# Routed experts of a hybrid decoder layer: 45 units of 128 slots for 50, with three experts in two units

## The chip, the cores and the metric

The kernel runs on one core of one Trainium2 chip. The metric is the device time of one execution in microseconds (us). All data are f32 in HBM; the one-hot matrices and index tables are bf16.

## The reference, cut to what matters

One step of a decoder layer for a prompt of 512 rows and 8 sample rows, T = 520 rows of width 1024: adaLN, two groups of attention heads, an output projection, and a mixture of experts, which is the part that the change touches:

```
scores = sigmoid(x @ w_router); biased = scores + e_bias
top 8 of 64 experts in the best 4 of 8 groups; wts = 2.5 * sel / sum(sel)
for each expert e:  a = silu(x @ w_gate[e]) * (x @ w_up[e]);  routed += (a * gate[:, e]) @ w_down[e]
out = routed + shared expert
```

There are 64 experts of width 256. Each row chooses 8, so there are 4160 pairs of row and expert, 65 for each expert in the mean, unevenly spread. An expert's weights are 1024 x 512 (gate and up, 2048 KB) and 256 x 1024 (down, 1024 KB).

## The kernel before, in words

**Ranks and slots.** After routing, the kernel counts the rows of each expert, sorts the experts by count (the first five, FIXED, keep the first ranks) and gives each row its slot within its expert. From there on an expert is its rank p.

**Units.** A unit is one pass over 128 slots, which are the 128 columns of the stationary operand and the 128 partitions of the result. Ranks 0 to 35 (NB = 36) have a unit each, a single. Ranks 36 to 63 share units in pairs, columns 0 to 63 and 64 to 127. `unit_table` makes the order: five singles, then two singles (at times one) and a pair in turn, and four singles (LATE) at the end; 50 units in all.

**One unit j, by engine.** VectorE writes a one-hot matrix of slot against row for each part (`onehot`, L1101). TensorE multiplies it with the table `comb` (`ids`, L725, bf16, 6 columns) and so gets for each slot the row number and the gate; VectorE makes indices of them (`take_ids`, L1119 and L1109 to L1113). GpSimd gathers the 128 rows of h2 (L1498). TensorE transposes them (`turn_rows`, L737), and VectorE (L1158) and ScalarE (L1338) copy them to xT. TensorE does gate and up (`up`, L750: 8 matmuls of 128 x 128 by 512 columns, accumulated over k). ScalarE applies silu (L1345), VectorE multiplies with up and gate (`gated`, L1152). TensorE transposes (`turn_act`, L759; copied at L1355) and does down (`down`, L774: two halves of 512 columns, each the sum of two matmuls). ScalarE (L1361) and VectorE (L1195) copy the result to y, and GpSimd adds its rows to one of two sums in HBM with an indirect DMA (L1502), one for a single and two for a pair. `into` deals the scatters to the two sums in turn. Each waits for the one before on its sum.

**Order.** The order on TensorE is written out: in loop pass j it issues up(j+1), turn_act(j), turn_rows(j+2), ids(j+4), down(j). A pair's matmuls stand inside the k loop: for each k first the one for columns 0 to 63, then the one for columns 64 to 127, each with its own expert's weights as the moving operand.

**Weights.** They go through six buffers (NBUF) in the order LOADS. SyncE issues the load of gate and up as soon as the up of the unit that used the buffer last is done, and that of down after its down (`after`).

**Overflow.** `count_more` compares the counts with the slots at unit 4. If an expert had more rows than slots, all engines would run a fallback loop over 64 experts once more.

Of the kernel before, what the change touches and what calls it, by code (L numbers as in the profile page):

```python
# [14 lines left out]
AX = mybir.AxisListType  # L15
# [4 lines left out]
KC = D // P  # L20
SEQ = 512
QB = SEQ // P
# [114 lines left out]


NB = 36
FIXED = 5  # L140
HALF = SLOTS // 2

LATE = 4


def unit_table():

    single = [(p,) for p in range(NB)]
    pairs = [(p, p + 1) for p in range(NB, NE, 2)]
    units, rest = single[:FIXED], single[FIXED:NB - LATE]  # L150
    for n, two in enumerate(pairs):
        units += rest[len(rest) * n // len(pairs):len(rest) * (n + 1) // len(pairs)] + [two]
    return units + single[NB - LATE:]

# [6 lines left out]
COUNT_AT = 4  # L161
LOADS = [p for places in UNITS for p in places]

NBUF = 6
LOAD = {p: n for n, p in enumerate(LOADS)}
UNIT = {p: j for j, places in enumerate(UNITS) for p in places}


def into(n):

    return n % 2 if n < NE - LATE else 0

# [78 lines left out]
def program(nc, I, O):  # L251
    es = ExitStack()
    with es:
# [51 lines left out]
        def sm(at, shape, parts=P):  # L305
            return view(small, at, shape, parts)
# [181 lines left out]
        gate = sm(652, [AHEAD])  # L488
        over_f = sm(656, [2], 1)
        gidx = [sb(f"gidx{u}", 1, U32) for u in range(AHEAD)]  # L490
# [48 lines left out]
        def landed_sums(a, j):  # L539

            return scattered[a], 16 * (ZEROS + added(a, LOAD[UNITS[j][-1]] + 1))

        def part(n, places):

            return slice(HALF * n, HALF * n + HALF) if len(places) == 2 else slice(0, SLOTS)

# [4 lines left out]
        def tensor_after(pe):  # L551
# [163 lines left out]
            def ids(j):  # L715
                pe.wait_ge(oh_set, j + 1)
                if j >= 1:
                    pe.wait_ge(id_step, j)
                else:
                    pe.wait_ge(tables_moved, 4)  # L720
                for n, p in enumerate(UNITS[j]):
                    of = part(n, UNITS[j])
                    for t in range(TT):
                        n_ = rows_of[t]
                        last = mm(pb[5][of, 0:6], lhsT=oh[0:n_, t, of], rhs=comb[0:n_, t, p, :], start=(t == 0), stop=(t == QB))  # L725
                last.then_inc(id_ready, 1)
# [13 lines left out]
            def up(j):  # L740
                for p in UNITS[j]:
                    pe.wait_ge(*gu_landed(LOAD[p]))
                pe.wait_ge(xTa_set, j + 1)
                pe.wait_ge(xTb_set, j + 1)
                if j >= 2:
                    pe.wait_ge(act_set, j - 1)
                for k in range(KC):
                    for n, p in enumerate(UNITS[j]):
                        of = part(n, UNITS[j])
                        last = mm(pb[j % 2][of, :], lhsT=xT[:, j % 2, k, of], rhs=wgu[LOAD[p] % NBUF][:, k, :],  # L750
                                  start=(k == 0), stop=(k == KC - 1))
                last.then_inc(gu_ready, 1)
# [9 lines left out]
            def down(j):  # L762
                pe.wait_ge(aT_set, j + 1)
                for p in UNITS[j]:
                    pe.wait_ge(*dn_landed(LOAD[p]))
                if j == 0:
                    pe.wait_ge(sy_read, 2 * TT)
                for hh in range(2):
                    if j >= 1:
                        pe.wait_ge(yB_set if hh else yA_set, j)  # L770
                    for c in range(2):
                        for n, p in enumerate(UNITS[j]):
                            of = part(n, UNITS[j])
                            last = mm(pb[6 + hh][of, :], lhsT=aT[:, j % 2, c, of],  # L774
                                      rhs=down_w(LOAD[p] % NBUF, c, hh), start=(c == 0), stop=(c == 1))
                    last.then_inc(y_ready, 1)
# [97 lines left out]
        def vector_after(dve):  # L874
# [203 lines left out]
            def count_more(r):  # L1078

                dve.wait_ge(experts_set, 2)  # L1080
                V.reduce_max(over_f[:, 0:1], cnt[:, 0:NB], AX.X).then_inc(route, 1)
                V.reduce_max(over_f[:, 1:2], cnt[:, NB:NE], AX.X).then_inc(route, 1)
                dve.wait_ge(route, r + 2)
                V.tensor_scalar(over_f[:, 0:1], over_f[:, 1:2], float(SLOTS - HALF), over_f[:, 0:1], ALU.add, ALU.max).then_inc(route, 1)
                dve.wait_ge(route, r + 3)
                V.tensor_scalar(cnt[:, 0:OVER], cst[0:1, C_TILES:C_TILES + OVER], over_f[:, 0:1], None, ALU.is_lt).then_inc(route, 1)
                dve.wait_ge(route, r + 4)
                V.reduce_sum(over_f[:, 1:2], cnt[:, 0:OVER], AX.X).then_inc(route, 1)
                dve.wait_ge(route, r + 5)
                V.tensor_copy(over[0:1, 0:1], over_f[:, 1:2]).then_inc(route_set, 1)  # L1090
                return r + 5

            def onehot(j):

                if j >= 1:
                    dve.wait_ge(id_ready, j)
                for n, p in enumerate(UNITS[j]):
                    wide = HALF if len(UNITS[j]) == 2 else SLOTS
                    for t in range(TT):
                        n_ = rows_of[t]  # L1100
                        last = V.tensor_scalar(oh[0:n_, t, wide * n:wide * n + wide], slotno[0:n_, 0:wide], slot[0:n_, t, p:p + 1],  # L1101
                                               None, ALU.is_equal)
                        if t < QB or n + 1 < len(UNITS[j]):
                            last.then_inc(route, 1)
                last.then_inc(oh_set, 1)
# [69 lines left out]
            for j in range(NU):  # L1175
# [10 lines left out]
                if len(UNITS[j]) == 2:  # L1186
                    V.tensor_copy(sidx2[u][0:HALF, :], gidx1[a][HALF:SLOTS, :]).then_inc(sidx2_set, 1)
                if j + AHEAD < NU:
                    take_ids(j + AHEAD)
                if j == COUNT_AT:  # L1190
                    steps = r + sum(5 * len(places) - 1 for places in UNITS[:j + AHEAD + 1])
                    dve.wait_ge(route, steps)
                    count_more(steps)
# [9 lines left out]
            for n in range(2):  # L1203
                dve.wait_ge(scattered[n], 16 * (ZEROS + added(n, NE)))
            dve.wait_ge(route_set, 1)
# [3 lines left out]
            with dve.If(more > 0):  # L1209

                V.tensor_scalar(slot[:, :, NB:NE], slot[:, :, NB:NE], float(SLOTS - HALF), None, ALU.add).then_inc(m_y, 1)
                with dve.Fori(0, more) as i:

                    dve.wait_ge(m_y, i * (NE + 1) + 1)
                    V.tensor_scalar(slot, slot, -float(SLOTS), None, ALU.add).then_inc(m_y, 1)
                    with dve.Fori(0, NE) as e:
                        j = i * NE + e
                        dve.wait_ge(scattered[0], j * 16 + 16 * (ZEROS + added(0, NE)))
                        dve.wait_ge(m_y, i * (NE + 1) + 2)
                        for t in range(TT):  # L1220
# [152 lines left out]
        def sync_after(sp):  # L1373
# [83 lines left out]
            sp.wait_ge(y_ready, 2 * (NU - LATE) + 2)  # L1457
            sp.wait_ge(scattered[1], 16 * (ZEROS + added(1, NE)))
            for t in range(TT):
# [28 lines left out]
        def pool_after(pool):  # L1488
# [24 lines left out]
            for j in range(NU):  # L1513
                u = j % 2
                if j + AHEAD < NU:
                    ask(j + AHEAD)
                pool.wait_ge(yA_set, j + 1)
                pool.wait_ge(yB_set, j + 1)
                pool.wait_ge(sidx_set, j + 1)
                for n, p in enumerate(UNITS[j]):  # L1520
                    if n:
                        pool.wait_ge(sidx2_set, sum(len(places) - 1 for places in UNITS[:j + 1]))
                    a = into(LOAD[p])
                    pool.wait_ge(scattered[a], 16 * (ZEROS + added(a, LOAD[p])))
                    scatter(u, sidx2[u] if n else sidx1[u], a, part(n, UNITS[j]))
            pool.wait_ge(route_set, 1)
            more = pool.value_load(over[0:1, 0:1], min_val=0, max_val=OVER)
            with pool.If(more > 0):
# [3 lines left out]
                with pool.Fori(0, more) as i:  # L1532
                    with pool.Fori(0, NE) as e:
# [3 lines left out]
                        gather(0, gidx1[0], xg_in[0])  # L1537
                        pool.wait_ge(scattered[0], j * 16 + 16 * (ZEROS + added(0, NE)))
                        pool.wait_ge(m_y, i * (NE + 1) + (e + 3))
                        pool.sem_inc(asked, 1)  # L1540
                        scatter(0, gidx1[0], 0)
            pool.wait_ge(scattered[0], more * (16 * NE) + 16 * (ZEROS + added(0, NE)))
            pool.wait_ge(scattered[1], 16 * (ZEROS + added(1, NE)))
            pool.sem_inc(routed_done, 1)
# [880 lines left out]
```

## Time and profile before

| | |
|---|---|
| median of 3 runs | 1336.12 us (1334.14 to 1341.52) |
| the profiled execution | 1335.09 us |
| its span in the trace | 1333.4 us |
| granted TensorE clock, mean | 0.948 |
| TensorE busy | 1181.1 us, 89% of the span |
| VectorE, ScalarE, GpSimd busy | 36%, 21%, 18% |
| routed experts | from 662 to 1301 us of the span |

Times in the trace are from the start of the span. A matmul of f32 leaves two records. A record's duration includes the way through the array, so that records overlap: the distance from one start to the next is the better measure. PEclk is the share of the full TensorE clock that was granted, 1.00 or 0.50 for its two levels.

### The profile page before, as it was taken

Reading aid. Unit: us, or ns where it says so; the run is one execution under the profiler, and the core shown is the slowest. Engines: PE = TensorE matmul, PEld = TensorE weight load, DVE = VectorE, ACT = ScalarE, POOL = GpSimd, SP = SyncE. Lnnn points to the kernel's source line nnn. Section 1 sums busy time; section 2 is a strip of 40 time slices with the busy share of each in tenths; the row PEclk is TensorE's granted clock in tenths of the full one; section 3 lists DMA queues with packets and bytes.
Section 4 is the critical chain, followed back from the end, with each engine's and each line's share of the span. In section 5 each row is a group of like instructions: output and inputs, shape, how many; then the busy total and the mean of one; then the engine's idle time right before and its main releaser. Section 6 shows DMA issues by size and latency. Waiting matters only on the chain.

```text
span 1333.4 us, 17713 instructions
## 1 busy us (share of the span) xinstructions
PE 1181.1 (89%) x5832; PEld 610.5 (46%) x5832; DVE 485.1 (36%) x1389; ACT 273.7 (21%) x612; POOL 244.7 (18%) x290
## 2 busy tenths in 40 slices
PE   3999999957787878999899999999899889899991
PEld 1687774324343335445344444444344334344340
DVE  2356457034443432345623222322222223223226
ACT  2232342123232224121111111111111111111110
POOL 0200000232333220000012222222122212222110
PEclk9999999989878888999999999999899989899896
DMA  9979999999999898999799999999999899999844
GB/s 370 421 285 347 333 369 332 341 361 350 391 326 388 334 377 303 359 312 383 253 382 330 354 386 387 383 383 356 387 347 387 305 391 360 349 341 369 306 148 145
DMA packets 92830, 457.72 MB, mean 343 GB/s; under 512 B 16040, under 2 KB 16584, under 8 KB 75968
## 3 DMA queue, kind: packets, MB, share of 16 engines
q1 hardware_dynamic: 59552, 347.80, 67.6%
q0 software_dynamic: 28912, 81.49, 19.6%
q10 hardware_dynamic: 4272, 27.27, 6.2%
q8 instruction: 48, 0.79, 0.2%
q14 instruction: 46, 0.38, 0.1%
HBM read 435.13 MB, written 106.77 MB: 406 GB/s over the span
## 4 chain that ended last, share of the span: by engine, by line
PE 67%; DMA 14%; DVE 6%; SPq 6%; issue 5%; ACT 1%; DVEq 0%; POOLq 0%
PE banks L750 23%; PE banks L774 11%; PE banks L1751 7%; DMA reg_w<-in_w_down 7%; PE banks L583 4%; PE banks L1741 4%; PE banks L737 3%; SPq L1576 2%; SPq L1577 2%; PE banks L645 2%; DMA reg_w<-in_cache_k 2%; DVE reg_s L2007 2%; PE banks L672 1%; PE banks L1918 1%; PE banks L1736 1%
## 5 line engine op out<-in xcount | busy, mean ns | idle before, releaser
L750 PE MATMUL banks<-reg_q,reg_w 128*128 128x512 f32 (+1 forms) x528 | 207.1, 623 | 19.5 <-issue 17.3
L750 PEld LDWEIGHTS banks<-reg_q,reg_w 128*128 128x128 f32 (+1 forms) x528 | 79.4, 174 | 141.8 <-issue 141.8
L1152 DVE SCALAR_TENSOR_TENSOR reg_w<-banks,small,reg_w 128x256 f32<-128x256 f32 x50 | 24.2, 484 | 314.5 <-ACT reg_w L1345 314.5
L774 PE MATMUL banks<-reg_q,reg_w 128*128 128x512 f32 (+1 forms) x324 | 132.7, 602 | 1.4 <-DMA reg_w<-in_w_down 0.9
L1498 POOL DMA_INDIRECT reg_w<-h_rows,gidx x50 | 51.9, 1039 | 410.1 <-DVE gidx L1113 353.3
L1502 POOL DMA_INDIRECT routed_sum<-reg_w,sidx x64 | 97.2, 1519 | 142.1 <-issue 75.9
L1345 ACT ACTIVATE reg_w<-banks 128x256 f32<-128x256 f32 x50 | 19.2, 384 | 442.5 <-PE banks L750 442.5
L1751 PE MATMUL banks<-hT,reg_q 128*128 128x260 f32 x384 | 88.3, 389 | 3.9 <-DVE spare L1973 2.3
L750 PE MATMUL banks<-hT,reg_w 128*128 128x512 f32 (+1 forms) x176 | 82.5, 624 | 0.0
L1751 PEld LDWEIGHTS banks<-hT,reg_q 128*128 128x128 f32 x384 | 73.6, 193 | 15.7 <-issue 4.3
L750 PE MATMUL banks<-spare,reg_w 128*128 128x512 f32 (+1 forms) x160 | 75.1, 625 | 6.0 <-issue 6.0
L1195 DVE COPY reg_w<-banks 128x512 f32<-128x512 f32 x50 | 34.6, 691 | 122.2 <-PE banks L774 122.2
L2007 DVE RECIPROCAL reg_s<-reg_s 128x520 f32<-128x520 f32 x16 | 54.4, 3398 | 63.3 <-ACT reg_s L2259 63.1
L750 PE MATMUL banks<-reg_s,reg_w 128*128 128x512 f32 (+1 forms) x160 | 75.6, 628 | 0.0
L774 PEld LDWEIGHTS banks<-reg_q,reg_w 128*128 128x128 f32 (+1 forms) x324 | 45.7, 166 | 52.3 <-issue 51.1
L774 PE MATMUL banks<-reg_w 128*128 128x512 f32 (+1 forms) x148 | 66.1, 598 | 0.5 <-ACT reg_w L1355 0.5
L1741 PE MATMUL banks<-reg_w,hT 128*128 128x512 f32 x128 | 56.0, 594 | 1.5 <-ACT reg_q L2273 0.8
L583 PE MATMUL banks<-reg_w,hT 128*128 128x512 f32 x128 | 55.5, 593 | 0.0
L1101 DVE TENSOR_SCALAR reg_q<-cst,reg_w 128x128 bf16<-128x128 bf16 (+3 forms) x320 | 53.5, 238 | 0.0
L2311 ACT COPY hT<-banks 128x128 f32<-128x128 f32 (+3 forms) x64 | 24.1, 427 | 141.8 <-PE banks L1851 141.0
L737 PE MATMUL banks<-cst,reg_w 128*128 128x128 f32 x400 | 51.9, 273 | 0.1
L1361 ACT COPY reg_w<-banks 128x512 f32<-128x512 f32 x50 | 29.3, 585 | 106.0 <-PE banks L774 97.2
(378 smaller groups left out, 1573.6 us busy)
## 6 DMA issues: line engine op xcount, KB each, us to landing
reg_q<-in_w_gate_up SPq DMA_DIRECT2D x33, 2048.0 KB, 37.4
reg_q<-in_w_down SPq DMA_DIRECT2D x33, 1024.0 KB, 35.5
out_win_k_s<-in_win_k SPq DMA_DIRECT2D x8, 4094.0 KB
out_win_v_s<-in_win_v ACTq DMA_DIRECT2D x6, 4094.0 KB
reg_w<-in_w_ada SPq DMA_DIRECT2D x11, 2048.0 KB, 15.0
hT<-in_w_gate_up SPq DMA_DIRECT2D x11, 2048.0 KB, 37.7
spare<-in_w_gate_up SPq DMA_DIRECT2D x10, 2048.0 KB, 39.0
reg_s<-in_w_gate_up SPq DMA_DIRECT2D x10, 2048.0 KB, 43.9
```

The lines of the kernel that those rows point to most:

```text
L583: last = mm(pb[n % 4][0:n_, :], lhsT=hT[:, k, t * P:t * P + n_], rhs=wslot[h][:, k, :], start=(i == 0), stop=(i == KC - 1))
L737: last = turn(pb[2 + hh][:, c * P:c * P + P], xg[:, j % 2, (hh * 4 + c) * P:(hh * 4 + c + 1) * P], ident)
L750: last = mm(pb[j % 2][of, :], lhsT=xT[:, j % 2, k, of], rhs=wgu[LOAD[p] % NBUF][:, k, :], start=(k == 0), stop=(k == KC - 1))
L774: last = mm(pb[6 + hh][of, :], lhsT=aT[:, j % 2, c, of], rhs=down_w(LOAD[p] % NBUF, c, hh), start=(c == 0), stop=(c == 1))
L1101: last = V.tensor_scalar(oh[0:n_, t, wide * n:wide * n + wide], slotno[0:n_, 0:wide], slot[0:n_, t, p:p + 1], None, ALU.is_equal)
L1195: V.tensor_copy(y[:, u, 512:1024], pb[7][:, :]).then_inc(yB_set, 1)
L1361: C(y[:, u, 0:512], pb[6][:, :]).then_inc(yA_set, 1)
L1498: nc.gpsimd.indirect_dma_start(xg[:, u, :], None, h2d, bass.IndirectOffsetOnAxis(ap=idx, axis=0), bounds_check=T - 1, oob_is_err=False).th ...
L1502: nc.gpsimd.indirect_dma_start(rsum[n], bass.IndirectOffsetOnAxis(ap=idx[0:of.stop - of.start, :], axis=0), y[of, u, :], None, bounds_chec ...
L1741: last = mm(to[:, 0:512], lhsT=hT[:, k, t * P:t * P + P], rhs=w[:, k, :], start=(k == 0), stop=(k == KC - 1))
L1751: last = mm(to[:, at], lhsT=w[:, k, n % 4 * P:n % 4 * P + P], rhs=moved, start=(k == 0), stop=(k == KC - 1))
L2007: V.reciprocal(rr[:, n % 2, :], rr[:, n % 2, :]).then_inc(rr_set, 1)
```

## The change

Ranks 0 to 15 (SOLO = 16) keep a unit each. Ranks 16 to 35 get the first 96 slots (WIDE) of a unit each. The last 32 columns (QUARTER) of two such units in a row hold slots 0 to 31 and 32 to 63 of one expert of rank 36 to 45; both units use that expert's weights, which stay in one buffer. Ranks 46 to 63 share nine units in pairs as before. That is 16 + 20 + 9 = 45 units. A part is now (rank, first column, columns, first slot). Where a part has 96 columns, `bands` cuts the matmuls into one of 64 and one of 32 columns, so that a new unit has three matmuls for each k in `up`, for each (half, c) in `down`, and for each block of rows in `ids`. There are 74 scatters for 64 and 45 gathers for 50, and the overflow count has a third class. The order of the units: five singles, then ten groups of none or one single, none or one pair and two new units, then four singles.

```diff
+SOLO = 16
 NB = 36
+QUARTER = SLOTS // 4
+WIDE = SLOTS - QUARTER
 def unit_table():
-    single = [(p,) for p in range(NB)]
-    pairs = [(p, p + 1) for p in range(NB, NE, 2)]
-    units, rest = single[:FIXED], single[FIXED:NB - LATE]
-    for n, two in enumerate(pairs):
-        units += rest[len(rest) * n // len(pairs):len(rest) * (n + 1) // len(pairs)] + [two]
-    return units + single[NB - LATE:]
+    single = [((p, 0, SLOTS, 0),) for p in range(SOLO)]
+    trios = []
+    for n, p in enumerate(range(SOLO, NB, 2)):
+        split = NB + n
+        trios.append([((p, 0, WIDE, 0), (split, WIDE, QUARTER, 0)), ((p + 1, 0, WIDE, 0), (split, WIDE, QUARTER, QUARTER))])
+    pairs = [((p, 0, HALF, 0), (p + 1, HALF, HALF, 0)) for p in range(NB + len(trios), NE, 2)]
+    units, rest = single[:FIXED], single[FIXED:SOLO - LATE]
+    for n, trio in enumerate(trios):
+        units += rest[len(rest) * n // len(trios):len(rest) * (n + 1) // len(trios)]
+        units += pairs[len(pairs) * n // len(trios):len(pairs) * (n + 1) // len(trios)] + trio
+    return units + single[SOLO - LATE:]
+def bands(first, n):
+    return [slice(first, first + n)] if n != WIDE else [slice(first, first + HALF), slice(first + HALF, first + WIDE)]
...
                 for k in range(KC):
-                    for n, p in enumerate(UNITS[j]):
-                        of = part(n, UNITS[j])
-                        last = mm(pb[j % 2][of, :], lhsT=xT[:, j % 2, k, of], rhs=wgu[LOAD[p] % NBUF][:, k, :],
-                                  start=(k == 0), stop=(k == KC - 1))
+                    for p, first, n, _ in UNITS[j]:
+                        for of in bands(first, n):
+                            last = mm(pb[j % 2][of, :], lhsT=xT[:, j % 2, k, of], rhs=wgu[LOAD[p] % NBUF][:, k, :],
+                                      start=(k == 0), stop=(k == KC - 1))
...
                     for c in range(2):
-                        for n, p in enumerate(UNITS[j]):
-                            of = part(n, UNITS[j])
-                            last = mm(pb[6 + hh][of, :], lhsT=aT[:, j % 2, c, of],
+                        for p, first, n, _ in UNITS[j]:
+                            for of in bands(first, n):
+                                last = mm(pb[6 + hh][of, :], lhsT=aT[:, j % 2, c, of],
...
-                V.reduce_max(over_f[:, 0:1], cnt[:, 0:NB], AX.X).then_inc(route, 1)
-                V.reduce_max(over_f[:, 1:2], cnt[:, NB:NE], AX.X).then_inc(route, 1)
+                V.reduce_max(over_f[:, 0:1], cnt[:, 0:SOLO], AX.X).then_inc(route, 1)
+                V.reduce_max(over_f[:, 1:2], cnt[:, SOLO:NB], AX.X).then_inc(route, 1)
+                V.reduce_max(over_f[:, 2:3], cnt[:, NB:NE], AX.X).then_inc(route, 1)
...
-                        last = V.tensor_scalar(oh[0:n_, t, wide * n:wide * n + wide], slotno[0:n_, 0:wide], slot[0:n_, t, p:p + 1],
+                        last = V.tensor_scalar(oh[0:n_, t, first:first + n], slotno[0:n_, base:base + n], slot[0:n_, t, p:p + 1],
```

The `ids` loop changes in the same way as those of `up` and `down`. Nothing outside the routed experts changes.

## Rows read from the trace of the kernel before

**Rows 1.** The page, part 1: busy us, share of the span, instructions.
```profile
PE 1181.1 (89%) x5832; PEld 610.5 (46%) x5832; DVE 485.1 (36%) x1389; ACT 273.7 (21%) x612; POOL 244.7 (18%) x290
```

**Rows 2.** Windows: busy by engine (PE, PEld, DVE, ACT, POOL), PEclk, DMA share, GB/s.
```profile
662.40:941.00 278.60, 276.88 (x1074) 130.97 (x1075) 82.27 (x372) 41.48 (x90) 65.91 (x52) 1.00 0.99 369
800.00:900.00 100.00, 100.00 (x407) 45.54 (x406) 29.79 (x137) 15.38 (x33) 24.62 (x19) 1.00 1.02 384
941.00:1300.60 359.60, 334.22 (x1252) 153.43 (x1250) 93.44 (x388) 49.22 (x107) 77.85 (x59) 0.95 0.90 334
```

**Rows 3.** TensorE's waits from 662 to 1301 us: total, times, longest.
```profile
PE banks L750 <- issue: 23.2, 6, 5.4
```

**Rows 4.** Timeline of TensorE, 799 to 841 us: a pair, then two singles.
```profile
803.36 0.64 PE L750 MATMUL banks<-reg_q,reg_w 128*64 128x512 f32 x1
803.37 0.64 PE L750 MATMUL banks<-hT,reg_w 128*64 128x512 f32 x1
803.84 0.59 PE L750 MATMUL banks<-reg_q,reg_w 128*64 128x512 f32 x1
...
810.38 0.44 PE L759 MATMUL banks<-cst,reg_w 128*128 128x128 f32 x2
...
811.62 0.74 PE L725 MATMUL banks<-reg_q 128*64 128x6 bf16 x10
812.29 3.70 PE L774 MATMUL banks<-reg_q,reg_w 128*128 128x512 f32 x8
815.83 7.03 PE L750 MATMUL banks<-spare,reg_w 128*128 128x512 f32 x16
...
823.79 0.35 PE L725 MATMUL banks<-reg_q 128*128 128x6 bf16 x5
824.07 0.64 PE L774 MATMUL banks<-reg_q,reg_w 128*64 128x512 f32 x1
...
827.13 0.59 PE L774 MATMUL banks<-reg_w 128*64 128x512 f32 x1
827.65 7.13 PE L750 MATMUL banks<-reg_s,reg_w 128*128 128x512 f32 x16
...
839.62 1.94 PE L750 MATMUL banks<-reg_q,reg_w 128*64 128x512 f32 x8
```

**Rows 5.** Timeline of TensorE, 655 to 700 us: two ups of singles.
```profile
683.16 7.03 PE L750 MATMUL banks<-reg_q,reg_w 128*128 128x512 f32 x16
...
694.93 5.31 PE L750 MATMUL banks<-hT,reg_w 128*128 128x512 f32 x12
```

**Rows 6.** Timeline of TensorE at 331, 643 to 650 and 52 us.
```profile
330.80 0.61 PE L1851 MATMUL banks<-hT,reg_q 128*64 128x128 f32 x8
331.34 0.85 PE L1876 MATMUL banks<-reg_w,reg_s 128*32 128x256 f32 x12
...
647.16 1.92 PE L591 MATMUL banks<-reg_w,hT 128*32 128x512 f32 x16
649.02 0.36 PE L725 MATMUL banks<-reg_q 128*128 128x6 bf16 x5
...
52.19 2.00 PE L1749 MATMUL banks<-hT,reg_s 128*32 128x260 f32 x32
```

**Rows 7.** DMA, 662 to 1262 us: total; scatters with us to landing.
```profile
DMA packets 34716, 217.42 MB, mean 362 GB/s; under 512 B 7983, under 2 KB 7983, under 8 KB 22141
...
routed_sum<-reg_w,sidx POOLq DMA_INDIRECT x58, 11.6
```

**Rows 8.** The page, part 5: busy, mean ns | idle before.
```profile
L1195 DVE COPY reg_w<-banks 128x512 f32<-128x512 f32 x50 | 34.6, 691 | 122.2 <-PE banks L774 122.2
...
L1101 DVE TENSOR_SCALAR reg_q<-cst,reg_w 128x128 bf16<-128x128 bf16 (+3 forms) x320 | 53.5, 238 | 0.0
```

**Rows 9.** Windows of TensorE's clock: in L672 with 8 columns; behind a wait.
```profile
655.90:659.40 3.50, 3.48 (x8) 0.64 (x8) 3.36 (x14) 0.00 (x0) 1.02 (x1) 1.00 0.58 238
997.60:999.20 1.60, 1.60 (x6) 0.58 (x4) 0.00 (x0) 0.00 (x0) 0.00 (x0) 0.50 0.96 376
```

More of the change, by code:

```diff
@@ L1 @@
+import itertools
 from contextlib import ExitStack
@@ L161 @@
 COUNT_AT = 4
-LOADS = [p for places in UNITS for p in places]
+LOADS = list(dict.fromkeys(p for parts in UNITS for p, _, _, _ in parts))
 NBUF = 6
 LOAD = {p: n for n, p in enumerate(LOADS)}
-UNIT = {p: j for j, places in enumerate(UNITS) for p in places}
+UNIT = {p: j for j, parts in enumerate(UNITS) for p, _, _, _ in parts}
+SENT = list(itertools.accumulate((len(parts) for parts in UNITS), initial=0))
+NSENT = SENT[NU]
 def into(n):
-    return n % 2 if n < NE - LATE else 0
+    return n % 2 if n < NSENT - LATE else 0
 def added(a, n):
@@ L488, in program @@
         gate = sm(652, [AHEAD])
-        over_f = sm(656, [2], 1)
+        over_f = sm(656, [3], 1)
         gidx = [sb(f"gidx{u}", 1, U32) for u in range(AHEAD)]
@@ L539, in landed_sums @@
         def landed_sums(a, j):
-            return scattered[a], 16 * (ZEROS + added(a, LOAD[UNITS[j][-1]] + 1))
-        def part(n, places):
-            return slice(HALF * n, HALF * n + HALF) if len(places) == 2 else slice(0, SLOTS)
+            return scattered[a], 16 * (ZEROS + added(a, SENT[j + 1]))
         def row(v_, t, c0, n):
@@ L720, in ids @@
                     pe.wait_ge(tables_moved, 4)
-                for n, p in enumerate(UNITS[j]):
-                    of = part(n, UNITS[j])
-                    for t in range(TT):
-                        n_ = rows_of[t]
-                        last = mm(pb[5][of, 0:6], lhsT=oh[0:n_, t, of], rhs=comb[0:n_, t, p, :], start=(t == 0), stop=(t == QB))
+                for p, first, n, _ in UNITS[j]:
+                    for of in bands(first, n):
+                        for t in range(TT):
+                            n_ = rows_of[t]
+                            last = mm(pb[5][of, 0:6], lhsT=oh[0:n_, t, of], rhs=comb[0:n_, t, p, :], start=(t == 0), stop=(t == QB))
                 last.then_inc(id_ready, 1)
@@ L740, in up @@
             def up(j):
-                for p in UNITS[j]:
+                for p, _, _, _ in UNITS[j]:
                     pe.wait_ge(*gu_landed(LOAD[p]))
@@ L763, in down @@
                 pe.wait_ge(aT_set, j + 1)
-                for p in UNITS[j]:
+                for p, _, _, _ in UNITS[j]:
                     pe.wait_ge(*dn_landed(LOAD[p]))
@@ L771, in down @@
                     for c in range(2):
-                        for n, p in enumerate(UNITS[j]):
-                            of = part(n, UNITS[j])
-                            last = mm(pb[6 + hh][of, :], lhsT=aT[:, j % 2, c, of],
-                                      rhs=down_w(LOAD[p] % NBUF, c, hh), start=(c == 0), stop=(c == 1))
+                        for p, first, n, _ in UNITS[j]:
+                            for of in bands(first, n):
+                                last = mm(pb[6 + hh][of, :], lhsT=aT[:, j % 2, c, of],
+                                          rhs=down_w(LOAD[p] % NBUF, c, hh), start=(c == 0), stop=(c == 1))
                     last.then_inc(y_ready, 1)
@@ L1080, in count_more @@
                 dve.wait_ge(experts_set, 2)
-                V.reduce_max(over_f[:, 0:1], cnt[:, 0:NB], AX.X).then_inc(route, 1)
-                V.reduce_max(over_f[:, 1:2], cnt[:, NB:NE], AX.X).then_inc(route, 1)
-                dve.wait_ge(route, r + 2)
-                V.tensor_scalar(over_f[:, 0:1], over_f[:, 1:2], float(SLOTS - HALF), over_f[:, 0:1], ALU.add, ALU.max).then_inc(route, 1)
+                V.reduce_max(over_f[:, 0:1], cnt[:, 0:SOLO], AX.X).then_inc(route, 1)
+                V.reduce_max(over_f[:, 1:2], cnt[:, SOLO:NB], AX.X).then_inc(route, 1)
+                V.reduce_max(over_f[:, 2:3], cnt[:, NB:NE], AX.X).then_inc(route, 1)
+                dve.wait_ge(route, r + 3)
+                V.tensor_scalar(over_f[:, 0:1], over_f[:, 1:2], float(SLOTS - WIDE), over_f[:, 0:1], ALU.add, ALU.max).then_inc(route, 1)
+                r += 1
+                dve.wait_ge(route, r + 3)
+                V.tensor_scalar(over_f[:, 0:1], over_f[:, 2:3], float(SLOTS - HALF), over_f[:, 0:1], ALU.add, ALU.max).then_inc(route, 1)
+                r += 1
                 dve.wait_ge(route, r + 3)
@@ L1096, in onehot @@
                     dve.wait_ge(id_ready, j)
-                for n, p in enumerate(UNITS[j]):
-                    wide = HALF if len(UNITS[j]) == 2 else SLOTS
+                for i, (p, first, n, base) in enumerate(UNITS[j]):
                     for t in range(TT):
                         n_ = rows_of[t]
-                        last = V.tensor_scalar(oh[0:n_, t, wide * n:wide * n + wide], slotno[0:n_, 0:wide], slot[0:n_, t, p:p + 1],
+                        last = V.tensor_scalar(oh[0:n_, t, first:first + n], slotno[0:n_, base:base + n], slot[0:n_, t, p:p + 1],
                                                None, ALU.is_equal)
-                        if t < QB or n + 1 < len(UNITS[j]):
+                        if t < QB or i + 1 < len(UNITS[j]):
                             last.then_inc(route, 1)
@@ L1186, in vector_after @@
                 if len(UNITS[j]) == 2:
-                    V.tensor_copy(sidx2[u][0:HALF, :], gidx1[a][HALF:SLOTS, :]).then_inc(sidx2_set, 1)
+                    _, first, n, _ = UNITS[j][1]
+                    V.tensor_copy(sidx2[u][0:n, :], gidx1[a][first:first + n, :]).then_inc(sidx2_set, 1)
                 if j + AHEAD < NU:
@@ L1190, in vector_after @@
                 if j == COUNT_AT:
-                    steps = r + sum(5 * len(places) - 1 for places in UNITS[:j + AHEAD + 1])
+                    steps = r + sum(5 * len(parts) - 1 for parts in UNITS[:j + AHEAD + 1])
                     dve.wait_ge(route, steps)
@@ L1203, in vector_after @@
             for n in range(2):
-                dve.wait_ge(scattered[n], 16 * (ZEROS + added(n, NE)))
+                dve.wait_ge(scattered[n], 16 * (ZEROS + added(n, NSENT)))
             dve.wait_ge(route_set, 1)
@@ L1209, in vector_after @@
             with dve.If(more > 0):
+                V.tensor_scalar(slot[:, :, SOLO:NB], slot[:, :, SOLO:NB], float(SLOTS - WIDE), None, ALU.add).then_inc(m_y, 1)
                 V.tensor_scalar(slot[:, :, NB:NE], slot[:, :, NB:NE], float(SLOTS - HALF), None, ALU.add).then_inc(m_y, 1)
                 with dve.Fori(0, more) as i:
-                    dve.wait_ge(m_y, i * (NE + 1) + 1)
+                    dve.wait_ge(m_y, i * (NE + 1) + 2)
                     V.tensor_scalar(slot, slot, -float(SLOTS), None, ALU.add).then_inc(m_y, 1)
@@ L1217, in vector_after @@
                         j = i * NE + e
-                        dve.wait_ge(scattered[0], j * 16 + 16 * (ZEROS + added(0, NE)))
-                        dve.wait_ge(m_y, i * (NE + 1) + 2)
+                        dve.wait_ge(scattered[0], j * 16 + 16 * (ZEROS + added(0, NSENT)))
+                        dve.wait_ge(m_y, i * (NE + 1) + 3)
                         for t in range(TT):
@@ L1457, in sync_after @@
             sp.wait_ge(y_ready, 2 * (NU - LATE) + 2)
-            sp.wait_ge(scattered[1], 16 * (ZEROS + added(1, NE)))
+            sp.wait_ge(scattered[1], 16 * (ZEROS + added(1, NSENT)))
             for t in range(TT):
@@ L1519, in pool_after @@
                 pool.wait_ge(sidx_set, j + 1)
[L1520 to L1525, printed above, removed]
+                for i, (_, first, n, _) in enumerate(UNITS[j]):
+                    if i:
+                        pool.wait_ge(sidx2_set, sum(len(parts) - 1 for parts in UNITS[:j + 1]))
+                    a = into(SENT[j] + i)
+                    pool.wait_ge(scattered[a], 16 * (ZEROS + added(a, SENT[j] + i)))
+                    scatter(u, sidx2[u] if i else sidx1[u], a, slice(first, first + n))
             pool.wait_ge(route_set, 1)
@@ L1537, in pool_after @@
                         gather(0, gidx1[0], xg_in[0])
-                        pool.wait_ge(scattered[0], j * 16 + 16 * (ZEROS + added(0, NE)))
-                        pool.wait_ge(m_y, i * (NE + 1) + (e + 3))
+                        pool.wait_ge(scattered[0], j * 16 + 16 * (ZEROS + added(0, NSENT)))
+                        pool.wait_ge(m_y, i * (NE + 1) + (e + 4))
                         pool.sem_inc(asked, 1)
                         scatter(0, gidx1[0], 0)
-            pool.wait_ge(scattered[0], more * (16 * NE) + 16 * (ZEROS + added(0, NE)))
-            pool.wait_ge(scattered[1], 16 * (ZEROS + added(1, NE)))
+            pool.wait_ge(scattered[0], more * (16 * NE) + 16 * (ZEROS + added(0, NSENT)))
+            pool.wait_ge(scattered[1], 16 * (ZEROS + added(1, NSENT)))
             pool.sem_inc(routed_done, 1)
```

## Prediction

> **What bounds the kernel now.** I read the page first. TensorE is busy 89% of the span, every other engine under 40% [rows 1]. The routed experts run from 662 to 1301 us, so I took that stretch in two windows: up to 941 us TensorE is busy 276.88 of 278.60 us at full clock, after it 334.22 of 359.60 us at 0.95; the DMA share is 0.99 and then 0.90 [rows 2]. TensorE sets the pace of the first part; in the second it is short of weights now and then. The waits of TensorE say how much: six waits ahead of the up projections for 23.2 us, the longest of all of them [rows 3]. "issue" stands where the profile sees no releaser; the code has only weights to wait for there.
>
> Then the timeline gives the price of a unit. From one up projection to the next a single unit takes 11.77 us where its neighbours are single too [rows 5]. A period single, single, pair runs from 803.36 to 839.62 us [rows 4], 36.26 us, so a pair costs 36.26 - 2 x 11.77 = 12.72 us. By these, 36 singles and 14 pairs are 423.7 + 178.1 = 601.8 us; the stage takes 638.2 [rows 2], so 36.4 us are waits and the slow clock behind them.
>
> The last thing to see is that a unit costs TensorE the same whether its columns hold tokens or not. An f32 matmul of 512 columns leaves two records; a single's up has sixteen in 7.03 us, the last 0.59 long, so they are 0.43 us apart and fill 6.87 us. The pair's sixteen 64-column matmuls take 7.02 us (803.36 to 810.38), because the two column halves start together (803.36 and 803.37) and run side by side [rows 4]. A unit of three parts is cheap only if its parts also run side by side.
>
> **The change, part by part.** The units are 16 single, 9 pairs and 20 of the new kind, T: 20 singles and 5 pairs go, 20 T come. What goes is 20 x 11.77 + 5 x 12.72 = 299.0 us.
>
> *The matmuls of a T.* Its 128 columns are cut in bands of 64, 32 and 32, and the loop issues them in this order for each k: the shape changes twice per k, eight times k in up and four times (half, c) in down. So what does a change of shape cost? The trace has it everywhere, always the same. Within one shape the next record starts 0.43 us on. The last 64-column record of down starts at 827.13 and the 128-column up behind it at 827.65, 0.52 us, with nothing to wait for [rows 4]. So a new shape starts only when the old one has streamed out, and some 0.095 us later. From 64 to 32 columns it is no different: eight records from 330.80, and the first of 32 columns at 331.34 [rows 6]; 512 columns stream in 0.43 us, so a record of 128 in 0.11; four rounds of two are 0.44, and 0.10 is left. The second record of a new shape is late too: 0.48 for 0.43 (803.36 to 803.84) [rows 4]. Per k this makes:
>
> - 64 columns: 0.48 + 0.52 = 1.00 us
> - the two of 32 side by side: the spread matmuls, four tiles of 32 in four rounds, take 647.16 to 649.02 = 1.86 us with the change behind them [rows 6]; less two rounds of 0.43 is 1.00; the smaller offset of two tiles makes it 0.99
>
> Together 1.99 us where one shape takes 0.86. Up is 8 x 1.99 = 15.9 us for 6.87 (+9.0). Down is 4 x 1.99 = 8.0 us for 3.54 (812.29 to 815.83; +4.4). Leaving and entering the 128-column shape adds about 0.3. The index matmuls are 0.28 us in a single (823.79 to 824.07) and 0.67 in two groups (811.62 to 812.29) [rows 4]; three groups make 1.0, with the change of shape +0.8. Sum: +14.5, so a T is 26.3 us, and 20 of them are 526 us.
>
> No row has two shapes on columns that don't overlap, where the wait could be absent. From below this bounds the cost by a T that costs a pair's 12.72 us and a third index group, 13.05 us (the rival below). From above: that the two records of each matmul alternate between the bands, four changes per k: 4 x 0.525 = 2.10 us, +0.11 x 12 x 20 = +27 us. I take the value between, with the two records of a band behind each other. The reason is L1749: its source issues two matmuls for one tile before it goes to the next, and still its 32 records, 8 rounds in each of four tiles, take 2.00 us [rows 6] and not four times that: tiles of one shape draw on their own instructions, so a band of 64 can run both its records before a new shape is asked for.
>
> The Trainium skill speaks against this change: "TensorEngine Tiling (Array Packing)", Key Properties, says that changing the tiling mode, not just the tile, drains the engine. The trace agrees in every change of shape I found, with 0.095 us. The skill's "TensorE: Matmul & The Clock Gate", The mechanism, on the other hand describes the column groups as masks of one instruction, whose tiles overlap; by that alone the bands would run side by side, and the sum would be the rival's.
>
> *Stalls.* The 217.42 MB that moved from 662 to 1262 us [rows 7] stay the same, weights and rows. Six experts now take one single, one pair and two T, 77 us; before, four took 36.3. At 3.15 MB each (2048 + 1024 KB) that is 245 GB/s of weights for 347. So the waits and the slow clock, 36.4 us, go nearly all; I take 36, the range keeps half of them.
>
> *Side work.* Scatters go from 64 to 74; each sum gets one per T, and a scatter lands in 11.6 us [rows 7], under 26 us. The one-hot rows of a T are ten VectorE instructions for five; VectorE is idle 122.2 us ahead of its copies of y alone, waiting for TensorE [rows 8]. The three more instructions of the overflow count run once, about 0.5 us, under the same idle time. If this cover went, one-hot would be some 50 x 0.24 = 12 us [rows 8]. A buffer of a split expert is held for two units; with the ring filled faster than it is used, this costs nothing. The gathers fall by 5.
>
> **Sum.** 526 - 299 - 36 = +191 us. The profiled execution took 1335.09 us, 1.7 over its span and 1.0 under the median. That gives 1526 us.
>
> **Rivals.**
>
> *Side by side* (faster): a band of 64 and two of 32 sit in other columns and don't wait for each other. T is 13.05 us, TensorE has 188.3 + 114.5 + 261 = 564 us, 38 less than 601.8. But the DMA then decides: 217.42 MB took 600 us at a share of 0.99 and 0.90; at 384 GB/s, which the fullest 100 us (800 to 900) reached [rows 2], it takes 566. So at most 34 us of those 600 are to be had, and scatters that land in 11.6 us, one for each sum in a unit of 13.05, eat at it. 1310 us. It decides as soon as the 32-column record starts before the 64-column one has ended. For it speaks that pairs do just this; against it, that each change of shape waits. The index groups of a pair come near its case: behind the 8-row matmul in columns 0 to 63 the next group's 128-row ones go to columns 64 to 127, and the two groups still take 0.67 us for the single's 0.28 [rows 4], with nothing saved.
>
> *Alternating records*: 1526 + 27 = 1553 us. For it: in the pair the first records of both halves start ahead of the second ones. Against it: L1749.
>
> *Slow clock*: half of the columns stand idle in a T, and the granted clock could fall to 0.50, the 1.2 GHz level, as in 997.60 to 999.20 behind a wait; the stream doubles, 12 x 1.71 x 20 = +410, 1936 us. Against it: eight-column matmuls of L672 ran at 1.00, the 2.4 GHz level [rows 9].
>
> *More tokens than slots*: were an expert of rank 16 to 35 over 96 tokens, or one behind it over 64, the fallback would run all 64 experts once more, over 64 x 11.77 = 750 us. The reference's routing on its inputs gives 126 for the largest, 84 at rank 16 and 62 at rank 36: it stays off.
>
> **How the numbers follow.** Forecast (bands one after the other, both records together) 0.66, at 1526, its own range 1500 to 1550: 18 us less if the second records aren't late, 18 more if half of the stalls stay. Alternating records 0.13 at 1553. Something in between or beyond, still slower, 0.08. Side by side 0.09 at 1310, of which 0.02 ends within 0.5%. Slow clock 0.03, overflow 0.01. The range 1500 to 1575 holds the first two and their bounds, 0.8. Within 0.5%, about what a measurement can tell from no change, is 1329 to 1343 us. Faster 0.07, same 0.02, slower 0.91.
>
> **What would show it.** In the timeline of a T: a 64-column record pair, then 1.0 us later the first of 32 columns; up in 15.9 us, down in 8.0, a T in 26.3 us, while single and pair stay at 11.8 and 12.7. TensorE waits in the stage near zero, clock 1.00, and TensorE's busy time about 1410 us. DMA in the stage near 275 GB/s for 362. L1502 x74, L1498 x45. The prediction is wrong if the 32-column record starts within 0.1 us of the 64-column one, and too low if four changes per k show.

## The result and the profile after

The change makes the kernel slower: 1513.37 us median (1511.40 to 1516.43, 4 runs) against 1336.22 us; the ratio is 1.1337, with a 95% interval of 1.1303 to 1.1371. The profiled execution took 1511.40 us, its span is 1509.7 us. The forecast was 1526 us.

Part 1 of the page of the changed kernel, and the window of its expert stage (columns as in [rows 2]):

```profile
PE 1390.7 (92%) x6652; PEld 581.3 (39%) x6652; DVE 482.5 (32%) x1411; ACT 266.0 (18%) x592; POOL 249.2 (17%) x295
```

```profile
660.20:1477.20 817.00, 815.73 (x3145) 254.26 (x3145) 172.93 (x782) 82.78 (x177) 148.30 (x115) 1.00 0.78 273
```

The stage grew from 638.2 to 817 us. TensorE is busy for 815.73 us of it, its granted clock is 1.00, the upper level, throughout, and the DMA has gone from 0.99 and 0.90 [rows 2] to a share of 0.78. The waits of TensorE in the stage, in the changed kernel, are these two rows and no others:

```profile
PE banks L762 <- DVE reg_w L1174: 1.6, 2, 0.9
PE banks L786 <- ACT reg_w L1373: 1.0, 2, 0.5
```

The 23.2 us ahead of the up projections [rows 3] are gone. So all of the loss is TensorE's own work. The timeline of TensorE in the changed kernel, from the up of one new unit (a T) to the up of the pair behind the next one, shows where:

```profile
871.08 1.62 PE L762 MATMUL banks<-reg_s,reg_w 128*64 128x512 f32 x3
872.09 0.62 PE L762 MATMUL banks<-reg_q,reg_w 128*32 128x512 f32 x1
872.54 0.59 PE L762 MATMUL banks<-reg_s,reg_w 128*32 128x512 f32 x1
872.54 0.59 PE L762 MATMUL banks<-reg_q,reg_w 128*32 128x512 f32 x1
873.07 1.62 PE L762 MATMUL banks<-reg_s,reg_w 128*64 128x512 f32 x3
...
886.96 0.44 PE L771 MATMUL banks<-cst,reg_w 128*128 128x128 f32 x2
887.23 1.04 PE L749 MATMUL banks<-cst,reg_w 128*128 128x128 f32 x8
888.20 0.98 PE L737 MATMUL banks<-reg_q 128*64 128x6 bf16 x15
889.11 0.64 PE L786 MATMUL banks<-reg_w 128*64 128x512 f32 x1
...
892.59 15.90 PE L762 MATMUL banks<-reg_q,reg_w 128*64 128x512 f32 x48
908.42 0.44 PE L771 MATMUL banks<-cst,reg_w 128*128 128x128 f32 x2
...
918.52 0.64 PE L762 MATMUL banks<-reg_q,reg_w 128*64 128x512 f32 x1
```

The first row is two records of 64 columns (`reg_s`, the wide expert) and the first 32-column record of the same expert; the next is the split expert's first 32-column record, at 872.09, 1.01 us after 871.08. So the 32-column bands wait until both records of the 64-column band have streamed, and 873.07, the next k, waits for the 32-column ones: 1.99 us for a k in which pairs and singles need 0.86. Up takes 886.96 - 871.08 = 15.88 us. In [rows 4] the pair's two halves started 0.01 us apart.

Here is a down of a T in the changed kernel, between the index matmuls of a single and the next up:

```profile
926.68 0.35 PE L737 MATMUL banks<-reg_q 128*128 128x6 bf16 x5
926.96 8.01 PE L786 MATMUL banks<-reg_q,reg_w 128*64 128x512 f32 x24
934.90 1.62 PE L762 MATMUL banks<-spare,reg_w 128*64 128x512 f32 x3
```

From 926.96 to 934.90 it is 7.94 us, for 3.54 in [rows 4].

The DMA, by its totals from 662 to 1440 us and its scatters with us to landing, in the changed kernel:

```profile
DMA packets 33822, 218.80 MB, mean 281 GB/s; under 512 B 7001, under 2 KB 7001, under 8 KB 21107
...
routed_sum<-reg_w,sidx POOLq DMA_INDIRECT x68, 8.8
```

About the same bytes as in [rows 7] in 778 us for 600. A scatter lands in 8.8 us for 11.6; there are more of them, but spread over more time (68 in 778 us for 58 in 600).

### The profile page after: what moved, and what is told of

Its sections match the earlier page's. It is cut to its first block, busy times and chain, and to the rows that moved or that the text cites. A ratio compares the mean times of both kernels' runs of the same rounds, so it can differ in the third digit from the quotient of the medians.

```text
span 1509.7 us, 19320 instructions
## 1 busy us (share of the span) xinstructions
PE 1390.7 (92%) x6652; PEld 581.3 (39%) x6652; DVE 482.5 (32%) x1411; ACT 266.0 (18%) x592; POOL 249.2 (17%) x295
## 4 chain that ended last, share of the span: by engine, by line
PE 80%; DMA 6%; DVE 6%; SPq 5%; issue 2%; ACT 1%; POOLq 0%; DVEq 0%
PE banks L762 33%; PE banks L786 16%; PE banks L1769 6%; PE banks L595 4%; PE banks L1759 3%; PE banks L749 3%; SPq L1594 2%; SPq L1595 2%; PE banks L657 2%; DVE reg_s L2025 2%; PE banks L737 2%; DMA reg_q<-in_cache_k 2%; PE banks L1936 1%; PE banks L684 1%; PE banks L1894 1%
## 5 line engine op out<-in xcount | busy, mean ns | idle before, releaser
L762 PE MATMUL banks<-reg_q,reg_w 128*64 128x512 f32 (+2 forms) x672 | 262.6, 602 | 1.6 <-DVE reg_w L1174 1.6
L786 PE MATMUL banks<-reg_q,reg_w 128*32 128x512 f32 (+2 forms) x450 | 179.7, 605 | 0.5 <-ACT reg_w L1373 0.5
L762 PE MATMUL banks<-reg_s,reg_w 128*32 128x512 f32 (+1 forms) x320 | 161.6, 609 | 0.0
L762 PEld LDWEIGHTS banks<-reg_q,reg_w 128*64 128x64 f32 (+2 forms) x672 | 73.5, 145 | 165.5 <-issue 165.5
L762 PE MATMUL banks<-spare,reg_w 128*32 128x512 f32 (+2 forms) x272 | 135.9, 605 | 0.0
L762 PE MATMUL banks<-hT,reg_w 128*64 128x512 f32 (+1 forms) x240 | 113.2, 603 | 0.0
L786 PE MATMUL banks<-reg_w 128*32 128x512 f32 (+2 forms) x234 | 103.0, 607 | 0.5 <-ACT reg_w L1373 0.5
L786 PEld LDWEIGHTS banks<-reg_q,reg_w 128*32 128x32 f32 (+2 forms) x450 | 43.3, 138 | 89.1 <-issue 87.8
L1117 DVE TENSOR_SCALAR reg_q<-cst,reg_w 128x32 bf16<-128x32 bf16 (+7 forms) x370 | 59.0, 232 | 0.0
L762 PEld LDWEIGHTS banks<-hT,reg_w 128*64 128x64 f32 (+1 forms) x240 | 27.2, 136 | 69.9 <-issue 69.9
L1379 ACT COPY reg_w<-banks 128x512 f32<-128x512 f32 x45 | 26.3, 585 | 147.2 <-PE banks L786 138.9
```

Of the source, the lines that this page charges most:

```text
L786: last = mm(pb[6 + hh][of, :], lhsT=aT[:, j % 2, c, of], rhs=down_w(LOAD[p] % NBUF, c, hh), start=(c == 0), stop=(c == 1))
L1117: last = V.tensor_scalar(oh[0:n_, t, first:first + n], slotno[0:n_, base:base + n], slot[0:n_, t, p:p + 1], None, ALU.is_equal)
```

## The experiments

Two sets, each with the kernel before on the same chip: 1333.73 us for the first four runs, 1331.90 us for the last three. Ratios are to that kernel.

**Bands of 32.** The wide part is cut in three bands of 32, so that every tile of a T has one shape.

```diff
-    return [slice(first, first + n)] if n != WIDE else [slice(first, first + HALF), slice(first + HALF, first + WIDE)]
+    return [slice(first, first + n)] if n != WIDE else [slice(q, q + QUARTER) for q in range(first, first + WIDE, QUARTER)]
```

> The 96 columns of a new unit are cut into three bands of 32 columns and not into 64 and 32, so that its four matmuls for each k all have the shape 128 x 32; all else as in the changed kernel. Theory (a new shape starts only when the old one has streamed out): no change of shape is left inside up and down, the four run side by side, up is 7.0 us for 15.9, a new unit about 13.4 us, TensorE needs about 570 us for the stage and the DMA becomes the limit: 1300 to 1325 us, faster than both. Rival (three or more streams of moving operands don't run side by side, whatever their shape): up stays at 13.7 us or more, 1480 us or more.

Measured: 1315.51 us, ratio 0.9846 (0.9803 to 0.9890). It is faster than the changed kernel and, by 1.5%, than the kernel before. Its timeline of TensorE, with an up, the index matmuls and the beginning of a down of a T:

```profile
733.50 7.07 PE L762 MATMUL banks<-reg_q,reg_w 128*32 128x512 f32 x64
740.50 0.44 PE L771 MATMUL banks<-cst,reg_w 128*128 128x128 f32 x2
740.78 1.04 PE L749 MATMUL banks<-cst,reg_w 128*128 128x128 f32 x8
741.74 1.23 PE L737 MATMUL banks<-reg_q 128*32 128x6 bf16 x20
742.90 1.06 PE L786 MATMUL banks<-reg_q,reg_w 128*32 128x512 f32 x8
```

64 records, 16 more than in the changed kernel, in 7.00 us for 15.88. Four streams run side by side. What holds this kernel now is in a window of its stage, which runs from 660 to 1283 us, and in the largest group of TensorE's waits:

```profile
740.00:1200.00 460.00, 422.92 (x2981) 171.24 (x2974) 127.68 (x600) 60.62 (x130) 116.15 (x90) 0.96 1.00 380
```

```profile
PE banks L762 <- issue: 34.2, 7, 10.1
```

For 460 us the DMA share is 1.00 at 380 GB/s, and TensorE waits 34.2 us ahead of up, more than before. In these 460 us the bytes set the pace.

**One change of shape for many.** The bands stay 64, 32 and 32, but the loops are turned round.

```diff
-                for k in range(KC):
-                    for p, first, n, _ in UNITS[j]:
-                        for of in bands(first, n):
+                for tiles in by_shape(j):          # all tiles of 64 columns, then all of 32
+                    for k in range(KC):
+                        for p, of in tiles:
```

> Same bands as the changed kernel (64, 32, 32), but all matmuls of 64 columns are issued before all of 32: over all k in up, over both c for each half in down. Two changes of shape are left in up for sixteen, four in down for eight. Theory: the streams are as long as before, only the changes go, 0.264 us for each pair of them: up 15.87 - 7 x 0.264 = 14.0 us, down 7.94 - 2 x 0.264 = 7.4 us, 20 x 2.4 = 48 us less, 1466 us. Rival (the streams would overlap and each change costs some 0.56 us by itself): up near 7.5 us, about 1340 us.

Measured: 1463.30 us, ratio 1.0978 (1.0925 to 1.1030). Against the changed kernel's 1.1337 that is 0.036 x 1335 = 48 us less, as forecast. Its timeline of TensorE, an up of a T and the transpose behind it:

```profile
872.57 14.02 PE L767 MATMUL banks<-reg_q,reg_w 128*64 128x512 f32 x48
886.52 0.44 PE L776 MATMUL banks<-cst,reg_w 128*128 128x128 f32 x2
```

13.95 us: the same 48 records without 14 of the 16 changes. The up at the same place in the changed kernel, also behind the down of a pair, takes 15.83 us (892.59 to 908.42 above), so each change that went carried 0.134 us, 0.27 for a pair of them. This splits the cost of a T. By the forecast's 0.264, its 24 changes carry 12 x 0.264 = 3.2 us; the rest is the stream that runs a second time, 64 columns first and then 32 (12 x 0.86 = 10.3 us).

**The rest of the structure.** A T does one matmul of 128 columns with the wide expert's weights; the split expert's share of up and down is left out.

```diff
-                    for p, first, n, _ in UNITS[j]:
-                        for of in bands(first, n):
+                    for p, of in whole(j):         # a new unit: [(wide expert, slice(0, SLOTS))]
```

> A new unit does its up and down with one matmul of 128 columns by the first expert's weights; the split expert's own matmuls are left out (its 32 columns get the wrong weights). Loads, gathers, one-hot rows, index matmuls and scatters are those of the changed kernel. Theory: a new unit takes 12.5 us, TensorE needs about 555 us, and what is left is what 45 units with all their loads and 74 scatters allow: 1295 to 1320 us, the same as the kernel with four bands of 32 within 10 us if the DMA sets the pace there. Rival (the scatters or the one-hot rows of the new units cost on their own): over 1336 us.

Measured: 1314.70 us, ratio 0.9844 (0.9797 to 0.9891), the same as with bands of 32, although its TensorE has less to do. TensorE waits for weights here too:

```profile
PE banks L766 <- issue: 40.5, 8, 9.9
```

At the pace of the loads, one-hot rows, the third group of index matmuls, the split buffer and ten more scatters add nothing that shows. What they cost where TensorE is the limit this run can't say; the lighter loads below do.

**The cut alone.** The kernel before, with 20 of its singles cut in the same three bands, all by one expert.

```diff
+CUT = (slice(0, 64), slice(64, 96), slice(96, 128))
+            def tiles(j):
+                if len(UNITS[j]) == 1 and 12 <= UNITS[j][0] < 32:
+                    return [(UNITS[j][0], of) for of in CUT]
+                return [(p, part(n, UNITS[j])) for n, p in enumerate(UNITS[j])]
...
-                    for n, p in enumerate(UNITS[j]):
-                        of = part(n, UNITS[j])
+                    for p, of in tiles(j):
```

> The kernel before, but in 20 of its 36 single units (ranks 12 to 31) up and down are cut into bands of 64, 32 and 32 columns, all by the one expert of the unit. 50 units, 64 scatters, one expert's weights in each. Theory (the change of shape alone is the cost): up + 9.0, down + 4.4 and some 0.3 us for each, 20 x 13.7 = 274 us, less the 36 us of stalls: about 1574 us. Rival (the cost of a new unit comes from two experts' weights, the split buffer or the third index group): under 1400 us.

Measured: 1560.23 us, ratio 1.1696 (1.1639 to 1.1753), 14 us under the forecast of 1574. The timeline of TensorE, one cut single:

```profile
870.25 15.90 PE L755 MATMUL banks<-hT,reg_w 128*64 128x512 f32 x48
886.08 0.44 PE L764 MATMUL banks<-cst,reg_w 128*128 128x128 f32 x2
...
887.51 8.01 PE L778 MATMUL banks<-reg_q,reg_w 128*64 128x512 f32 x24
895.45 0.64 PE L755 MATMUL banks<-spare,reg_w 128*64 128x512 f32 x1
```

Up takes 15.83 us and down 7.94 us, as in a T. With one expert's weights, no split buffer and 50 units, the cost is the same; it comes with the cut. It is 8.96 + 4.40 = 13.4 us a unit; the 0.3 us that I had added for the edges is not there. A whole period of two cut singles and a pair (849.46 to 912.32, from one up to the same one of the next period) takes 62.86 us for 36.26, 13.3 us for each cut single. 20 x 13.3 = 266 us, and the time rose by 226.5, so some 40 us of stalls went and not 36.

**Number of matmuls.** The same singles in four bands of 32.

```diff
-CUT = (slice(0, 64), slice(64, 96), slice(96, 128))
+CUT = tuple(slice(32 * q, 32 * q + 32) for q in range(4))
```

> The kernel before with the same 20 single units cut as in the run with bands of 64, 32 and 32, but in four bands of 32 columns: more matmuls (32 for 24 in up), no change of shape inside. Theory: four run side by side, only entering and leaving the shape costs, 0.3 to 0.5 us a unit, part of it in stalls: 1330 to 1345 us. Rival (the number of matmuls and of weight loads makes the cost): above the 1560 us of the three bands.

Measured: 1334.51 us, ratio 1.0021 (1.0002 to 1.0040). A third more matmuls than with three bands, and by the ratios 223 us less. The number of instructions and weight loads is not the cost.

**Lighter loads.** Both of these fetch half of gate and up for 58 of 64 experts.

```diff
-                load_gu(n % NBUF, I["w_gate_up"][ds(expert_of(n), 1), :, :].rearrange("a p n -> (a p) n"))
+                sp.dma_start(wgu[u].rearrange("p a b -> p (a b)")[:, 0:2048], w[:, 0:2048]
```

In the kernel with bands of 32:

> The kernel with four bands of 32, but 58 of the 64 loads of gate and up fetch only half of their columns of SBUF, 1024 KB for 2048 KB (the other half keeps an older expert's weights, so that part of the result is left out); 61 MB less in the stage. Theory (with bands of 32 the DMA is the limit): the waits for weights and the slow clock behind them go, a new unit takes 12.5 to 13.0 us, some 548 us from the first up to the last for 608: 1250 to 1265 us. Rival (the scatters, 74 of them with one or two in flight, or the one-hot rows set the pace): 1290 us or more.

Measured: 1255.77 us, ratio 0.9431 (0.9403 to 0.9458).

In the kernel before:

> The kernel before with the same half loads of gate and up. Theory: TensorE was its limit but for 36 us of waits and slow clock, which go: 1290 to 1303 us. Against the kernel with bands of 32 and half loads this gives what five units less are worth when the DMA is no limit, some 40 us. Rival (the waits are for something else than weights): 1325 us or more.

Measured: 1293.37 us, ratio 0.9723 (0.9689 to 0.9757). The stage with bands of 32 and half loads, and then that of the kernel before with half loads, in windows:

```profile
660.00:1222.00 562.00, 558.50 (x3739) 236.36 (x3737) 176.80 (x792) 83.44 (x179) 148.31 (x115) 1.00 0.88 288
```

```profile
662.00:1255.00 593.00, 591.64 (x2314) 275.98 (x2312) 175.30 (x756) 90.76 (x198) 142.78 (x109) 1.00 0.84 269
```

Both are TensorE's alone, at clock 1.00. All waits of TensorE in the first of the two stages, with its 74 scatters and ten one-hot instructions for each T, are these:

```profile
PE banks L762 <- DVE reg_w L1174: 1.6, 2, 0.9
PE banks L786 <- ACT reg_w L1373: 1.0, 2, 0.5
PE banks L749 <- DMA reg_w<-h_rows,gidx: 1.0, 1, 1.0
```

The side work doesn't hold TensorE here either; of the new structure only the additional index matmuls are paid on TensorE itself. So weights held the kernel before for 38.5 us (1331.9 to 1293.4) and the one with bands of 32 for some 60 (1315.5 to 1255.8; the two medians are of two chips). Five units less, with four bands of 32, are worth 37.6 us (1293.4 to 1255.8), of which the DMA lets through about half: 18 us by the medians, 20 by the ratio.

## Why the prediction was right, step by step

- **What bounds the kernel.** Right. The waits and the slow clock were sized at 36.4 us; the half loads took 38.5 us off, and the cut singles some 40. The 601.8 us for the units are a little high: the first two ups of the stage are 8.85 us apart and not 11.77 (662.45 to 671.30), the last ones 11.4.
- **The change of shape.** Right, and the size too: 1.99 us for each k, up 15.88 us for 15.9, down 7.94 for 8.0. The waiting between shapes had been read only where the columns overlap, and in index groups; the rows above show it for columns that don't, the first of the unknowns. The second, whether the records of a band stay together, is settled by the same row: two 64-column records, then the 32-column ones, two changes for each k and not four. L1749, from which this was argued, has tiles of one shape only, so here the prediction was an argued bet, with 0.13 on the other way, and not a reading. "TensorEngine Tiling (Array Packing)", Key Properties, in the Trainium skill, says that a change of the tiling mode drains the engine; the trace agrees: the 1.01 us, less 0.48 and 0.43 for two records (as in [rows 4]), leave 0.10 us, and no record of the new shape starts earlier.
- **The price of a T.** A little high. In a whole round of the order (single, pair, two T; 76.3 us from one single's up at 765.23 to the next at 841.51) a T is (76.3 - 11.77 - 12.72) / 2 = 25.9 us for 26.3. The index matmuls are 0.91 us (888.20 to 889.11), so +0.63 for the +0.8 that I took, and the edges cost next to nothing: ahead of a T's up that follows the down of a pair, 64 columns stand on both sides, and no change is paid (889.11 to 892.59, 3.48 us for 3.54).
- **The sum.** 15 us too high against the profiled 1511.4: 0.4 x 20 = 8 us by the T, 3 to 4 by stalls that were larger than 36, 2 by a stage that began at 660.2 and not at 662.4, ahead of anything that the change touches; 1 to 2 us are left open. The busy time of TensorE came out at 1390.7 us for the 1410 that I had named.
- **Stalls.** Right that they go, and a little small in size: 2.6 us of waits are left, none for weights, and the DMA moves 273 GB/s for the 275 that I had put.
- **Side work.** Right. None of TensorE's waits in the changed kernel is for a scatter, a gather or a one-hot row, and with bands of 32 and half loads 3.6 us of waits are left in all.
- **Rivals.** Side by side is what bands of 32 do, and they took 1315.5 us for the 1310 that this rival was given; its limit, the DMA, was right as well. Alternating records, a slow clock and the overflow loop didn't come.

## What to carry to other kernels

In all rows here, column tiles run side by side only while they all have one shape. So cut a part of 96 columns in three of 32 and not in 64 and 32, even if it is one matmul more. If shapes must mix, put all matmuls of one shape behind each other, but that saves only the changes (48 us by the ratios, where bands of 32 took off 199), not the doubled stream. And before units are merged to save TensorE, see whether the DMA has room: of the 37.6 us that five units are worth it let through about half.

## What the runs showed of the hardware

- From a 64-column band to a 32-column one in other columns the array waits as it does between overlapping ones: 1.01 us from the first record of the one to the first of the other, of which 0.86 is the stream of two records.
- With half of the columns idle at any time in a T, but TensorE busy for 815.73 of 817 us, the granted clock stayed at 1.00, the upper level, for the whole stage.
- A change of shape carries 0.134 us with the late second record of the new shape (15.83 us for an up with 16 changes, 13.95 with two).
- Four tiles of 32 with two experts' weights as moving operands cost 7.00 us, a pair's two of 64 cost 7.02 [rows 4].
